# First eight modulation units read as rows and multiplied on TensorE, x asked for first, zero fill after the first h

**Trace summary.** The page is one execution under the profiler, slowest core; times in us unless marked ns, Lnnn a source line. Parts: engine busy times, 40 slices in busy tenths (PEclk is TensorE's granted clock), DMA queues, the critical chain, the costliest instruction groups (busy, mean ns, idle before and its releaser), DMA issues.

```text
span 2699.2 us, 29069 instructions
## 1 busy us (share of the span) xinstructions
PE 2457.3 (91%) x11256; PEld 1917.3 (71%) x11256; DVE 1604.9 (59%) x1875; ACT 1225.5 (45%) x1306; POOL 188.5 (7%) x182
## 2 busy tenths in 40 slices
PE   3999999998999999689999989989969999999868
PEld 2787788886777787468888868768746666666646
DVE  6777765544667746553323345444268988888843
ACT  1322322223455535342222234443248888888732
POOL 1001000001000000010000010000003322222010
PEclk6999999999999999889999999989979999999969
DMA  7554455532222131013232322123349999999831
GB/s 266 187 185 159 138 182 168 172 129 86 63 75 66 63 94 63 31 55 101 93 102 91 106 82 83 44 70 102 126 171 386 398 401 401 396 398 400 324 121 55
DMA packets 256244, 447.68 MB, mean 166 GB/s; under 512 B 13936, under 2 KB 222732, under 8 KB 230796
## 3 DMA queue, kind: packets, MB, share of 16 engines
q1 hardware_dynamic: 247052, 416.84, 43.3%
q0 software_dynamic: 5344, 18.09, 2.0%
q10 hardware_dynamic: 3744, 11.27, 1.1%
HBM read 429.40 MB, written 16.78 MB: 165 GB/s over the span
## 4 chain that ended last, share of the span: by engine, by line
PE 70%; DMA 11%; DVE 9%; ACT 6%; issue 3%; SPq 0%; ACTq 0%; POOL 0%; POOLq 0%; DVEq 0%
PE pj L1885 19%; PE pj L1887 19%; PE pj L1886 19%; DMA eraw<-in_w_dram 10%; ACT ew_hi L918 3%; DVE ew_lo L1523 2%; PE M L1875 2%; PE M L1984 1%; DVE acc L1223 1%; PE M L2084 1%; DMA raw<-in_ada_w_dram 1%; PE M L2085 1%; DVE y L1255 1%; PE pj L1902 1%; PE pj L1901 1%
## 5 line engine op out<-in xcount | busy, mean ns | idle before, releaser
L1885 PE MATMUL pj<-h_hi,w_hi 128*128 128x512 f32 x1600 | 645.0, 403 | 28.1 <-DVE h_lo L1274 11.3
L1231 DVE TENSOR_TENSOR w_lo<-raw,w_hi 128x1024 fp32r<-128x1024 f32 (+1 forms) x300 | 358.0, 1226 | 505.2 <-ACT w_hi L782 504.4
L1887 PE MATMUL pj<-h_hi,w_lo 128*128 128x512 f32 x1600 | 628.6, 393 | 0.0
L1886 PE MATMUL pj<-h_lo,w_hi 128*128 128x512 f32 x1600 | 628.5, 393 | 0.0
L1523 DVE TENSOR_TENSOR ew_lo<-eraw,ew_hi 128x2048 fp32r<-128x2048 f32 x198 | 451.6, 2287 | 68.6 <-ACT ew_hi L918 67.3
L918 ACT ACTIVATE ew_hi<-eraw 128x2048 fp32r<-128x2048 f32 x198 | 378.5, 1914 | 63.8 <-PE pj L2093 27.1
L782 ACT ACTIVATE w_hi<-raw 128x1024 fp32r<-128x1024 f32 (+1 forms) x300 | 298.2, 1036 | 200.9 <-PE pj L1887 142.2
L1885 PEld LDWEIGHTS pj<-h_hi,w_hi 128*128 128x128 f32 x1600 | 304.0, 190 | 102.0 <-issue 39.4
L1887 PEld LDWEIGHTS pj<-h_hi,w_lo 128*128 128x128 f32 x1600 | 303.5, 190 | 65.7
L1886 PEld LDWEIGHTS pj<-h_lo,w_hi 128*128 128x128 f32 x1600 | 304.2, 190 | 63.1 <-issue 2.2
L2084 PE MATMUL M<-ew_hi,xgT 128*128 128x512 f32 x528 | 212.1, 402 | 1.9 <-DVE xgT L1528 1.9
(11 more groups left out here) (433 smaller groups left out, 3003.1 us busy)
## 6 DMA issues: line engine op xcount, KB each, us to landing
eraw<-in_w_dram SPq DMA_DIRECT2D x198, 1024.0 KB, 11.8
raw<-in_ada_w_dram SPq DMA_DIRECT2D x48, 1024.0 KB, 5.1
raw<-in_f_w_in_dram SPq DMA_DIRECT2D x44, 1024.0 KB, 5.0
raw<-in_w_in_dram SPq DMA_DIRECT2D x20, 1024.0 KB, 5.1
raw<-in_f_w_out_dram SPq DMA_DIRECT2D x16, 1024.0 KB, 4.8
raw<-in_m_w_in_dram SPq DMA_DIRECT2D x16, 1024.0 KB, 5.3
raw<-in_a_w_in_dram SPq DMA_DIRECT2D x12, 1024.0 KB, 5.1
y_rows<-ytok ACTq DMA_DIRECT2D x33, 256.0 KB, 6.4
```

Of the source, the lines that this page charges most:

```text
L1231: V.send(TN(w_lo[:, q % 4, 0:z - b, :], raw[:, n % 3, b - s0:z - s0, :], w_hi[:, q % 4, 0:z - b, :].bitcast(F32), ALU.subtract), s("lo_rea ...
L1885: mm(o, wh, hi[:, k, :], start=k == 0, stop=False)
L1886: mm(o, wh, lo[:, k, :], start=False, stop=False)
L1887: ins = mm(o, wl, hi[:, k, :], start=False, stop=k == G["nk"] - 1)
```

**Old kernel.**

| what | value |
|---|---|
| median of 3 runs | 2700.48 us (2699.02 to 2704.93) |
| profiled execution | 2700.9 us, span 2699.2 us |
| TensorE busy | 2457.3 us, 91% |
| VectorE busy | 1604.9 us, 59% |
| ScalarE busy | 1225.5 us, 45% |
| mean granted clock of TensorE | 0.96 |
| x (2048 KB), issue to landing | 10.6 us |
| zero fill (8 x 480 KB), issue to landing, median | 12.6 us |
| modulation or weight unit (1024 KB), issue to landing, median | 5.0 to 5.1 us |

**Computes.**

```python
mod = (jax.nn.silu(c) @ ada_w + ada_b).reshape(bsz, DEPTH, 2, 3, D_MODEL)   # ada_w is 1024 x 12288, f32
for i in range(DEPTH):
    shift, scale, gate = (mod[:, i, 0, k][:, None, :] for k in range(3))
    h = rmsnorm(x, norm_g[i, 0]) * (1.0 + scale) + shift
    if i % N_MIXERS == 0:
        y = short_conv_mixer(h, a_w_in[j], a_conv_w[j], a_w_out[j])
...
```

**Change tried.** The first eight modulation units are now 128 rows of `ada_w` by its first 2048 columns, 8 KB in one piece for each partition. TensorE multiplies each with one column of silu(c): 16 matmuls with a weight tile of 128x128 and one moving column, each into a column of its own in PSUM. VectorE adds the eight partial results when it makes the first coefficients. Units 6 and 7 come behind the first projection unit in the ring. The square sums of x are taken in two halves, after row units 3 and 5. x is asked for on ScalarE's queue as its first instruction. ScalarE squares x before it splits the first projection unit. The zero fill of the overflow rows in DRAM waits for the first h.

```diff
+EARLY = 8
@@ plan
-    ada_next(8)
+    ada_next(EARLY - 2)
     for j in range(4):
         grp("conv_c", j, "a_w_in", D + 256 * j, 8)
-        ada_next()
+        ada_next(1 if j else 2)
         grp("conv_v", j, "a_w_in", 2 * D + 256 * j, 8)
-        ada_next()
+        ada_next(j > 0)
         grp("conv_b", j, "a_w_in", 256 * j, 8)
         ada_next()
@@ build
             if what == "ada":
-                ada_at.setdefault(g_seen + 1, []).append(n)
+                if n >= EARLY:
+                    ada_at.setdefault(g_seen + 1, []).append(n)
@@ sync
-            sp.dma_start(xtok[:, :, :], I["x"][0].rearrange("(t p) d -> p t d", p=P)).then_inc(s("x_in"), 16)
...
-                    if w3 == "ada":
-                        sp.wait_ge(s("ada_acc"), g3 + 1)
+                    if w3 == "ada" and g3 < EARLY:
+                        sp.wait_ge(s("ada_summed"), g3 + 1)
+                    elif w3 == "ada":
+                        sp.wait_ge(s("ada_acc"), g3 + 1 - EARLY)
...
+                if what == "ada" and g < EARLY:
+                    sp.dma_start(raw[:, n % 3, :, :].rearrange("p k n -> p (k n)"),
+                                 I["ada_w"][P * g:P * g + P, 0:2 * D]).then_inc(s(f"raw_in{n % 3}"), 16)
+                    return
@@ gpsimd
                 V.link(g.memset(zrow[:, :], 0.0))
+                pool.wait_ge(s("h_ready"), DT)
                 for b in range(8):
                     pool.dma_start(ydram[NE * BK + 120 * b:NE * BK + 120 * b + 120, :], zrow[0:120, :]).then_inc(
                         s("y_cleared"), 16)
@@ scalar
+            act.dma_start(xtok[:, :, :], I["x"][0].rearrange("(t p) d -> p t d", p=P)).then_inc(s("x_in"), 16)
             act.wait_ge(s("const_ready"), 1)
...
                     V.send(A(y[:, i, :], x[:, i, :], ACT.Square), s("sq_ready"))
+                if r == 0:
+                    advance(0)
                 act.wait_ge(s("xsum_ready"), r + 1)
...
-            advance(0)
             step(0)
@@ vector
+                    if what == "ada" and g < EARLY:
+                        continue
...
+                src = M[:, c % 3, c0:c0 + n]
+                if c == 0:
+                    src = mod[:, 0:n]
+                    V.link(v.tensor_reduce(src, M[:, 0, 0:EARLY * n].rearrange("p (k j) -> p j k", j=n), AX, ALU.add))
+                V.link(TN(mod[:, c0:c0 + n], src, cols[:, C_ADAB + c0:C_ADAB + c0 + n], ALU.add), s("coef_read"))
@@ tensor
+            def ada_rows(k):
+
+                n = units.index(("ada", k, 0, 8))
+                pe.wait_ge(s(f"raw_in{n % 3}"), raw_at[n])
+                if k == 0:
+                    pe.wait_ge(s("sil_ready"), 1)
+                for j in range(16):
+                    ins = mm(M[:, 0, 16 * k + j:16 * k + j + 1], raw[:, n % 3, j // 2, P * (j % 2):P * (j % 2) + P],
+                             sil[:, k:k + 1], start=True, stop=True)
+                ins.then_inc(s("ada_summed"), 1)
...
-            for u in ada_at[0]:
-                ada_sum(u)
-            step(0)
+            for k in range(EARLY):
+                ada_rows(k)
+                if k == 3:
+                    step(0, range(4))
+                elif k == 5:
+                    step(0, range(4, DT))
```

More of the change, by code:

```diff
@@ L1215, in advance @@
                         dve.wait_ge(s(f"raw_in{n % 3}"), raw_at[n])
-                        if u == 0:
+                        if u == EARLY:
                             dve.wait_ge(s("sil_ready"), 1)
@@ L1238, in coefficients @@
                 dve.wait_ge(s("ada_summed"), (12 * r + 12) if gate_part else (12 * r + 8))
-                V.link(TN(mod[:, c0:c0 + n], M[:, c % 3, c0:c0 + n], cols[:, C_ADAB + c0:C_ADAB + c0 + n], ALU.add),
-                       s("coef_read"))
+                src = M[:, c % 3, c0:c0 + n]
[3 more added lines that the diff above has]
+                V.link(TN(mod[:, c0:c0 + n], src, cols[:, C_ADAB + c0:C_ADAB + c0 + n], ALU.add), s("coef_read"))
                 ng = C_NG + 8 * (4 * (r // 2) + 2 * (r % 2))
@@ L1848, in ada_sum @@
                 c = chunk_of(u)
-                pe.wait_ge(s("ada_acc"), u + 1)
+                pe.wait_ge(s("ada_acc"), u + 1 - EARLY)
                 if u % 12 in (0, 8) and c >= 3:
@@ L1855, in ada_sum, with step @@
                 ins.then_inc(s("ada_summed"), 1)
-            def step(r):
+            def ada_rows(k):
[7 more added lines that the diff above has]
+                ins.then_inc(s("ada_summed"), 1)
+            def step(r, part=range(DT)):
                 if 1 <= r <= 4:
@@ L1872, in step @@
                     pe.wait_ge(s("HS_ready"), 4)
-                for i in range(DT):
+                for i in part:
                     pe.wait_ge(s("sq_ready"), 8 * r + i + 1)
                     ins = mm(M[:, 3, :], ones[:, :], y[:, i, :], start=i == 0, stop=i == DT - 1)
-                ins.then_inc(s("xsum_ready"), 1)
+                if part[-1] == DT - 1:
+                    ins.then_inc(s("xsum_ready"), 1)
             def products(g, G, k, q, k0, part, last):
```

**After the run.** Run time stayed within half a per cent, up by 0.23%.

The changed kernel takes 2707.7 us (median of 18 runs, 2698.37 to 2712.65) against 2701.84 us for the kernel before (18 runs in the same sessions, 2697.2 to 2704.93): a ratio of 1.0023, 95% interval [1.0016, 1.003]. It is slower by about 6 us, where about 9 us less had been forecast.

A forecast was written before the change was run, and what follows sets the result against it. TensorE, busy without a gap from the first projection on, was taken to pass the start's gain to the end: 15.3 + 38 + 8 + 3.9 = 65.2 us against 74.3, 9 us less, so 2691 us, range 2679 to 2703.

The forecast's parts named there:

- What the start gains passes on to the end: From the first projection TensorE is busy without a gap, so a gain or loss before it reaches the end nearly whole.
- The sum for the first product: Time until the first projection's first product starts: 15.3 + 38 + 8 + 3.9 = 65.2 us against 74.3, 9 us less.
- last sum or row to first product: From the end of the modulation sums to the first projection's first product: 3.9 us, as in the profile before.
- The start: x, asked for near 1 us, lands near 8.5; 6.0 us of transposes and the last copy put the first row unit near 15.3.
- The rows: 256 matmul records on TensorE, half at each clock level, about 0.1 or 0.2 us each: 38 us in all.
- The square sums: Square sums of x, put between the row units on TensorE: 8 us against 9.7 before, raising the clock at times.
- One likeliest case: Half of the row records at each clock level, first product at 65.2 us, time 2691 us; chance of faster 0.66.
- The strongest way to slower: Clock at half through nearly all rows: first product at 83.8 us, 9.5 later, time 2710 us; chance of slower 0.14.
- The fill: 3.9 MB of zero fill shared queues with x and the first unit; moved beside the first weight loads, it costs little.

**Why the prediction was wrong.**

**The main cause.** The change moved the first eight modulation units from VectorE to TensorE, and there they take longer on the same path. VectorE's eight reductions took 32.3 us before (27.41 to 59.69 us), and the last sum over the partitions 1.0 us. On TensorE the eight units are 16 fp32 matmuls each, 256 records, and took 40.9 us in one profile of the changed kernel (23.75 + 8.44 + 8.69) and 48.6 us in another (26.45 + 11.02 + 11.15). TensorE was never idle in them, but it had one moving column per matmul, and its granted clock fell to 0.50, 1.2 GHz: a record then took 0.21 us, against 0.108 us at 2.4 GHz. With half of the matmuls left out the first product started at 51.7 us in place of 74.3 or 83.6, which shows that the records bound the start and the loads did not.

What the change gained ahead of them came from the zero fill for the most part. Without it beside x and the first unit, the kernel before could start its reductions at 20.97 us; the changed kernel, which also asks for x first, started its rows at 18.9 to 19.2 us. With the fill spread out in both, the changed kernel took 2713.52 us and the other 2693.47 us, 20.05 us less. Of the 16.0 us between their first products the row records account for 15.1 (48.4 us against 33.3), the square sums cut in two for 3.3, and the earlier start and the shorter way from the last sum to the product give 1.8 and 0.6 back. Asking for x first, the order of the first units and the cut of the square sums were not undone one by one with the rest as before.

**What the start gains passes on to the end: right, within a few us.** The prediction said so, as TensorE is busy without a gap in 90:120 us of the profile before. Two profiles of the same changed kernel differ by 9.3 us at the first product and by 10.8 us in the span. With the fill moved alone the first product came 6.8 us earlier and the median fell by 8.4 us, though the span of the one profile by 3.6 only. And the first profile of the changed kernel, with its first product where it had been, has a span 1.8 us longer than before; 0.97 us of that is a wait for a weight; the rest is open.

**The sum for the first product: the step that failed, 65.2 us against 74.3 and 83.6.** The forecast of 9 us less rested on this sum. Three of its terms were too small, and one was 0.6 us too large. In the first profile the start (3.6 us), the square sums (3.2) and the rows (2.9) share the miss; in the second the rows alone are 10.6 us of it:

| term | predicted | first profile | second profile |
|---|---|---|---|
| first row unit starts | 15.3 us | 18.9 | 19.2 |
| 256 row records | 38 | 40.9 | 48.6 |
| square sums | 8 | 11.2 | 12.5 |
| last sum or row to first product | 3.9 | 3.3 | 3.3 |
| first product | 65.2 | 74.3 | 83.6 |

- *The start.* x was taken to land at 8.5 us, with the transposes right behind. It did land early, at 9.3 us, 8.5 us after it was asked for at 0.8. But the small parameter loads now ran beside its 2 MB. TensorE could transpose them only at 10.7 us, against 7.3 before, and they come ahead of x in its program, so the transposes of x began at 11.8 us. The first row unit then waited 1.3 us for VectorE's last copy.
- *The rows.* The prediction took half of the records at each clock level, at about 0.1 and 0.2 us. In the first profile the halves were nearly right (an estimated 125 records at half clock), and the prices, taken a little low, made the miss: 128 records at 0.108 us and 128 at 0.21 are 40.7 us, against 40.9 measured. In the second profile the halves failed: only about a fifth of the records ran at full clock. With the square sums moved behind all rows the clock stayed at 0.50 from 22 to 74 us, and the 256 records took 51.9 us. So the sums between the rows do raise the clock, as the prediction said, but only for a few us behind each half, and how much of the rows that covers changes from execution to execution.
- *The square sums.* Cut in two, each half of 8 records begins at half clock after a run of rows. The two halves took 11.2 and 12.5 us. One piece took 9.7 us before and 9.9 us behind all rows of the changed kernel, so the cut cost 1 to 3 us by itself. No row stood behind the 8 us of the sum.

**One likeliest case: there are several.** The square sums fall differently against the changes of the clock from execution to execution. In 18:22 us the granted clock was 1.00 in one profile of the changed kernel and 0.79 in the other, in 54:58 the mean was 0.50 and 0.56, and in 62:66 it was 1.00 and 0.50. The Trainium skill, on the page "TensorE: Matmul & The Clock Gate", section "What's actually happening" of Part 1, says that what watches TensorE is free-running: "it doesn't reset when your kernel starts". The two profiles agree with that: the same program saw its clock fall in 22:26 in one (mean 0.62) and already in 18:22 in the other (mean 0.79). The median of 2707.7 us lies between two kinds of execution, one near 2705 us and one near 2711 us, mostly with a lower mean clock; that they differ in this start is shown for the two profiles and inferred for the others. The first profile alone, with its first product where it had been, would have suggested that the change does nothing.

**The strongest way to slower, as forecast: one profile shows it.** It said that the rows stay at half clock, 15.3 + 51 + 13.6 + 3.9 = 83.8 us to the first product and a time of 2710 us, and with the other slower cases it had a chance of 0.14. The second profile has 83.57 us, by 19.2 + 48.6 + 12.5 + 3.3, and its execution took 2713.6 us; 8 of the 18 executions of the changed kernel took over 2710 us. It had the mechanism and was given too small a chance. That its sum comes within 0.3 us is in part luck: a start 3.9 us too early was made up by 2.4, 1.1 and 0.6 us too much in the other terms.

**The fill: half right.** That it held back the first modulation unit was right: the kernel before, with only the fill moved and spread over the projections, started its first product at 67.5 us in place of 74.3 and took 2693.47 us, a ratio of 0.9969 [0.9958, 0.9981]. In the changed kernel this gain went into the earlier start of the rows, and TensorE's records took it back. That the fill would find room behind the first h was right for the changed kernel's order, where TensorE waited 0.97 us for a weight in one profile and not at all in the other. In the order before, the same burst made a load take 34.4 us that took 25.6 us without it, TensorE waited 4.1 us, and the kernel was back at 2702.3 us, a ratio of 1.0004 [0.9995, 1.0012]. Spreading the fill did not make the changed kernel faster (2713.52 us, 1.0038 [1.0026, 1.005]).

**What to carry to other kernels.**

Work that goes to an idle TensorE is not free if it lies on the path: price it at the clock that its own shape keeps up, and price it as records. Here 256 one-column records took 41 to 49 us, and 52 with no wide matmuls between them, where VectorE needed 32.3. Move one part at a time: moving the zero fill alone, spread over the projections, gave 0.3%, and that was hidden in a change that lost 0.2%. Where a stage stands at the edge of a change of clock, one profile is one of several outcomes; compare it with the spread of the times before reading it.

**What the runs showed of the hardware.**

- Matmuls with one moving column, back to back, left the granted clock at 0.50: with all rows in one piece it fell between 21 and 22 us and stayed there to their end at 70.3 us, with TensorE busy throughout. Eight square-sum records with 512 columns raised it to 1.00 each time.
- A record (a weight load of 128x128 fp32 with one column behind it) came every 0.108 us at 2.4 GHz and every 0.21 us at 1.2 GHz. For the load of the weights alone the Trainium skill ("TensorE: Matmul & The Clock Gate", section "LDWEIGHTS (loading the stationary operand)") gives columns / 1.2 ns, which for 128 columns makes an estimate of 107 ns. The spacing at full clock agrees with that, and the spacing at half clock is twice as long. The weight loads' own records overlap and are longer, 0.19 us at full and 0.33 us at half clock.
- Eight DMAs of 480 KB asked for at once lengthened a weight load of 1 MB beside them: one took 22.0 us in the changed kernel, where none took over 11.9 us with the fill spread, and one took 34.4 us in the order before, where the same load took 25.6 us without the burst.
- Small parameter loads were ready for TensorE 3.4 us later (10.7 us against 7.3) when a 2 MB load had been asked for just ahead of them on another queue. That the 2 MB are the reason is inferred from their running side by side.
